# Sparse attention of a transformer block: another order of the units in a head, and another dealing of the query projection

### What is the reference?

```python
def block_fn(args):            # for each block of 64 queries, 8 heads in 2 groups
    s_c = einsum(q_blk, k_cmp) * scale + table[rel_bucket(dist_c)]      # 31 compressed keys
    p_c = masked_softmax(s_c, dist_c >= 0)
    o_c = einsum(p_c, v_cmp)
    ...
    s_s = einsum(q_blk, k_sel) * scale + table[rel_bucket(dist_s)]      # selected branch
    o_s = einsum(masked_softmax(s_s, dist_s >= 0), v_sel)
    ...
    s_w = einsum(q_blk, k_w) * scale + table[rel_bucket(dist_w)]        # window branch
    o_w = einsum(masked_softmax(s_w, mask_w), v_w)
    return g[0] * o_c + g[1] * o_s + g[2] * o_w
```

### Which lines change?

The eight softmax units of a head stand in a new order, in which the selected branch runs up through its chunks while the window branch runs down, taking turns. The window units that carry compressed scores are now found by branch and chunk instead of by position. The slices of the query projection move: slices 3 to 7 of the next head, before at units 1, 2, 3 as (3, 4), (5, 6), (7), now stand at units 0, 1, 2, 3 as (3), (4), (5), (6, 7); slices 0, 1, 2 of the head after that, before at units 5, 6, 7, now stand at 5, 6 and 8.

```diff
-    UNITS = [(br, c) for br in range(2) for c in range(TC)]
+    UNITS = [(0, 0), (1, 3), (0, 1), (1, 2), (0, 2), (1, 1), (0, 3), (1, 0)]
...
-                        if u in (1, 2, 3) and not (isinstance(h, int) and h == HEADS - 1):
-                            project(h + 1, 1 - s, ((3, 4), (5, 6), (7,))[u - 1])
-                        if u in (5, 6, 7) and not (isinstance(h, int) and h >= HEADS - 2):
-                            project(h + 2, s, (u - 5,))
+                        if u < 4 and not (isinstance(h, int) and h == HEADS - 1):
+                            project(h + 1, 1 - s, ((3,), (4,), (5,), (6, 7))[u])
+                        if u in (5, 6, 8) and not (isinstance(h, int) and h >= HEADS - 2):
+                            project(h + 2, s, ({5: 0, 6: 1, 8: 2}[u],))
...
-                    joined = len(UNITS) - TC <= u < len(UNITS) - 1
+                    joined = u < len(UNITS) and UNITS[u][0] == 1 and UNITS[u][1] < TC - 1
```

### Where does the old version spend its time?

How to read it: one execution, slowest core, us unless ns; L and a number is a source line. 1 busy time by engine, 2 the same in 40 slices (tenths; PEclk the granted TensorE clock), 3 DMA queues, 4 the chain that set the end, 5 groups by cost and what they waited for, 6 DMA issues and landing times. The chain is left out here.

```text
span 1816.9 us, 22999 instructions
## 1 busy us (share of the span) xinstructions
PE 1706.8 (94%) x8474; PEld 971.9 (53%) x8474; DVE 814.7 (45%) x2082; ACT 437.6 (24%) x1063; POOL 113.5 (6%) x141
## 2 busy tenths in 40 slices
PE   6999999999999999999999888889899899999987
PEld 3666565576767888665333333323368455644432
DVE  6566764525666555463222222212555463333324
ACT  3323223215552000014011010101222351322221
POOL 1100000000101000000000000000100000011100
PEclk9999999999999999999999999999999899999999
DMA  9856462801112422489999999999512225899995
GB/s 361 327 190 249 173 250 100 309 27 45 66 57 85 170 85 79 202 320 358 421 425 427 427 425 428 426 427 424 193 47 77 93 117 227 324 412 425 424 427 199
DMA packets 64508, 465.48 MB, mean 256 GB/s; under 512 B 10343, under 2 KB 11687, under 8 KB 43024
## 3 DMA queue, kind: packets, MB, share of 16 engines
q1 hardware_dynamic: 51456, 395.62, 54.1%
q0 software_dynamic: 11792, 64.28, 9.1%
q10 hardware_dynamic: 1152, 4.19, 0.6%
HBM read 455.44 MB, written 25.59 MB: 265 GB/s over the span
## 5 line engine op out<-in xcount | busy, mean ns | idle before, releaser
L2507 PE MATMUL moe_ps<-moe_up,moe_hg 128*64 128x512 f32 x1520 | 358.5, 597 | 45.6 <-DMA moe_up<-in_exp_gate 21.4
L2507 PEld LDWEIGHTS moe_ps<-moe_up,moe_hg 128*64 128x64 f32 x1520 | 110.2, 137 | 245.6 <-issue 187.2
L2546 PE MATMUL moe_ps<-moe_down,moe_midT 128*64 128x512 f32 x720 | 161.1, 596 | 3.9 <-DVE moe_midT L2661 3.9
L571 PE MATMUL mx_pair<-hT,hg_w 128*128 128x512 f32 x336 | 149.0, 596 | 0.0
L2686 DVE TENSOR_TENSOR x<-x,moe_ps 128x512 f32<-128x512 f32 (+1 forms) x112 | 62.1, 554 | 183.3 <-PE moe_ps L2478 183.3
L2632 ACT ACTIVATE moe_sig<-moe_ps 128x512 f32<-128x512 f32 (+1 forms) x32 | 15.7, 490 | 509.2 <-PE moe_ps L2507 509.1
L2671 DVE SCALAR_TENSOR_TENSOR moe_res<-moe_ps,moe_route_slot_share,moe_gain 128x512 f32<-128x512 f32 x64 | 45.1, 746 | 157.8 <-PE moe_ps L2546 157.8
L571 PEld LDWEIGHTS mx_pair<-hT,hg_w 128*128 128x128 f32 x336 | 62.1, 190 | 72.3 <-issue 71.5
L2546 PEld LDWEIGHTS moe_ps<-moe_down,moe_midT 128*64 128x64 f32 x720 | 49.0, 137 | 94.8 <-issue 87.5
L220 DVE CUSTOM_DVE_ANT_0 rest_w<-rest_w,onT 128x1024 f32<-128x1024 f32 x80 | 92.6, 1219 | 8.9 <-DMA rest_w<-in_mod_late 8.9
L2478 PE MATMUL moe_ps<-moe_res,moe_pair_placed 128*64 128x512 f32 (+1 forms) x448 | 93.0, 489 | 0.0
(11 more groups left out here) (513 smaller groups left out, 2664.0 us busy)
## 6 DMA issues: line engine op xcount, KB each, us to landing
moe_down<-in_exp_down SPq DMA_DIRECT2D x44, 2048.0 KB, 37.1
moe_up<-in_exp_up SPq DMA_DIRECT2D x31, 2048.0 KB, 40.4
moe_up<-in_exp_gate SPq DMA_DIRECT2D x31, 2048.0 KB, 36.1
moe_up<-in_exp_in SPq DMA_DIRECT2D x31, 2048.0 KB, 24.6
rest_w<-in_mod_second POOLq DMA_DIRECT2D x7, 2560.0 KB, 15.2
hg_w<-in_w_hg SPq DMA_DIRECT2D x32, 512.0 KB, 7.6
rest_w<-in_mod_rest POOLq DMA_DIRECT2D x8, 2048.0 KB, 8.7
xn<-in_w_merge SPq DMA_DIRECT2D x32, 512.0 KB, 4.4
```

Of the source, the lines that this page charges most:

```text
L571: last = pe.matmul(proj[bank][:, :], w[s][:, kc, :], k.hT[:, kc, :], start=(kc == 0), stop=(kc == KC - 1))
L2507: last = pe.matmul(self.up_ps[u][e * SLOTS:(e + 1) * SLOTS, :], self.hg[m % 2][:, kc, e * SLOTS:(e + 1) * SLOTS], part, start=(kc == 0), s ...
L2546: last = pe.matmul(self.res_ps[side][e * SLOTS:(e + 1) * SLOTS, :], self.midT[:, f, e * SLOTS:(e + 1) * SLOTS], w[:, e, side * 512:(side + ...
```

### How fast was the old version?

| what | us |
|---|---|
| median of 3 runs (lowest, highest) | 1817.12 (1814.54, 1820.74) |
| profiled execution, its own time | 1818.75 |
| its span | 1816.9 |
| TensorE busy over the span | 1706.8 (94%) |
| VectorE / ScalarE busy over the span | 814.7 (45%) / 437.6 (24%) |
| query projection in the attention stage, 128x512 matmuls x112 | 55.1 busy, 596 ns each |
| products with the values, 128x128 matmuls x320 | 46.5 busy, 276 ns each |
| transposes of the weights, 128x128 x160 | 28.3 busy, 275 ns each |
| stretch 527 to 548 us (seventh and last head): TensorE / VectorE busy | 19.12 / 16.62 of 21.00 |

### Faster or slower?

About level: a run takes 0.20% more time than it did.

| what | before | after |
|---|---|---|
| median of 12 runs, us (lowest to highest) | 1815.98 (1813.61 to 1820.74) | 1819.69 (1816.06 to 1823.82) |
| ratio after / before, 95% interval | | 1.0020 (1.0012 to 1.0028) |
| profiled execution, its own time / its span, us | 1818.75 / 1816.9 | 1822.24 / 1820.5 |
| from the keeping of the first query to the first matmul of the merge, us | 158.62 | 161.70 |

The kernel became slower by 3.7 us; the interval of the ratio makes that 2.2 to 5.1 us. In the two profiled executions the attention stage, counted from the start of the first query copy (398.33 and 398.16) to the start of the merge's first matmul (556.95 and 559.86), is 3.08 us longer.

What follows compares the result with a forecast made beforehand. The prediction took TensorE to bound the attention stage where the change acts; seven waits of some 0.5 us (3.5 us) plus about 0 in the last head gave +3.5 us, most reaching the end: 1820.5 us, range 1815 to 1825.5.

Steps and rivals of the forecast that it cites:

- TensorE as the limit: Mid attention stage: TensorE busy all of 18.00 us, so in heads 0 to 6 the new order can at best be free.
- The wait at the product of unit 3: After the query projection TensorE has 1.04 us of work, the weights copy needs about 1.53: some 0.5 us wait a head.
- The reason given beside it: Projection ends a unit's slice later, slices 6 and 7 together at unit 3; unit 4 has no slice to fill the gap.
- Seven waits: The some 0.5 us TensorE wait comes seven times, 3.5 us, most of which should reach the kernel's end.
- The last head: No projections there; VectorE with its token sums sets the pace (16.62 of 21.00 us), same work in any order: about 0.
- the way to the other side: Alternating lengths remove waits in the last two heads (TensorE idles up to 5 us), copy not late: 1812 us; faster 0.07.

### Why was the prediction right in its sum, and where it was wrong?

The main cause of the measured 3.7 us (1815.98 to 1819.69; 1820.5 was forecast) is a wait of TensorE that the new order of the units opens once a head: ScalarE copies the transposed weights of unit 3 only after it has kept the next head's query, and TensorE, which needs the copy, runs out of work before it is there. In the profiled executions the attention stage, from the first query copy to the merge, grew by 3.08 us, and moving that copy ahead of the query's on ScalarE, in the changed kernel, brought 2.91 us of it back. The same move in the kernel before changed the stage by 0.02 us. The launches' medians moved by 2.5 and 2.2 us with it, so they do not tell the two apart; the stage does.

- TensorE as the limit, so that balance gains nothing: right. From 411 to 533 us it was busy for 121.90 of 122.00 us before; with the wait removed it was busy for all of 122.00, and a head took 19.56 us against 19.51 before.
- The wait at the product of unit 3, some 0.5 us a head: right in place and nearly in size. In four heads the copy was available to TensorE 1.42 us after the projection's end (forecast 1.53), it had work for 1.04, and waited 0.38; another 0.11 went into that product's first weight load, which was not foreseen. That the two errors cancelled, to 0.49 in all, is luck. In the other three heads the copy was there after 1.32 us, and the loss 0.39.
- The reason given beside it, that the projection ends a slice later with slices 6 and 7 together and that unit 4 has no slice any more: wrong. Unit 4 had none before either. With the order changed alone and the old dealing, the product came the same 1.42 us after the projection; with the dealing changed alone, no gap opened there. What counts is what stands behind the projection: before, six matmuls, one transpose and a score of 512 columns; now four matmuls, three transposes and a score of 159. The order alone sets that.
- Seven waits, together 3.5 us: all seven came, with 4 x 0.49 + 3 x 0.39 = 3.13 us. Between the first and the last keeping of a query stand six of them, 2.74 us, and that stretch grew by 3.03. The other 0.3 us lie in two heads, in which the first transpose waits for a copy on ScalarE (the next point but one). Ahead of the first keeping the stage grew by 1.03 us and behind the last it shrank by 0.98, as the projection now ends later within a head; the seventh wait lies in that last stretch and counts there in part, since removing the waits shortened it by 0.22 us. That the stage's 3.08 us come near to 3.5 is partly luck: those 0.3 us were not in the sum.
- The last head, about 0, and the way to the other side, that alternating lengths take the waits out of the last two heads: about 0 it was. With the copy moved ahead, the stretch behind the last keeping is 27.09 us against 28.29 before, and 1.04 us of that is the later keeping; 0.16 us are left.
- Not foreseen: the order has a second cost. With the order alone a head took 20.33 us, 0.32 more than with the whole change. There the first transpose of a head has to wait for ScalarE's copy of the compressed weights of the head before, and the short last window unit leaves TensorE too little work meanwhile (0.28 us without work at one such boundary). The slice moved to unit 8 covers most of it; over six heads the dealing gives back 1.9 us. What is left of it is in two of the six heads, 0.12 and 0.19 us. The stage was 4.99 us longer than before with the order alone and 3.08 us with the whole change.

The Trainium skill says of ScalarE's and VectorE's queues, on the page "Perfetto Trace Analysis" under "Tensor Engine Instruction (MATMUL, LD_WEIGHTS)", that they are strict FIFO. The runs agree: in the changed kernel the copy of unit 3 had its input, the transposes that end at 469.77 (469.28 + 0.49), more than 3 us early and started only behind the query's, at 473.07 after 472.49; where the program put it ahead, it started at 468.82, and the query's at 471.50.

### What carries over to other kernels?

Where an engine is full, as TensorE was here, look not at the balance of the units but at each place where an engine's queue stops for another, and count the work that the full engine has until the result is back (here 1.04 us against 1.42). An instruction that has all it needs should not be queued behind one that waits: exchanging two instructions on ScalarE took 2.91 us of the stage's 3.08 away. Try the same cure where the wait is absent, too: the launch times alone fell there almost as much (2.2 us against 2.5), and only the stage (0.02 us against 2.91) told the two apart. And a change of two parts wants each part tried alone: here the order by itself cost the stage 5.0 us and the dealing by itself 1.2, yet both together 3.1.

### What did the runs show of the hardware?

A wait on a pipelined TensorE looks smaller than it is. In the changed kernel a head lost 0.50 us on average, but the profile counts about 0.2 us of idle time at the product of unit 3 that waits for its copy, in four heads, and none in the others. For the stretch of 411 to 528 us it names only this for TensorE (line waited for: us in all, times, longest), 0.9 us where some 3 were lost:

```profile
PE at_o L1233 <- ACT at_pT L1289: 0.9, 4, 0.2
```

The modelled end of the score ahead of that product reaches to 473.40 while the next group could have started at 473.23 and started at 473.61; and the 0.11 us of the uncovered weight load stands as busy time (0.94 us for six matmuls instead of 0.83). The distance between equal instructions of two heads gave the whole loss. The Trainium skill says on the same page and in the same section that the profiler estimates the end of a TensorE instruction; the trace agrees, with 0.21 us of idle time shown where the starts give 0.38, and none where they give 0.28.
